# Attention scores: from fp32 products over 64 rows to split fp32r products over 128 rows

**Profile.** The page is one execution under the profiler, slowest core; times in us unless marked ns, Lnnn a source line. Parts: engine busy times, 40 slices in busy tenths (PEclk is TensorE's granted clock), DMA queues, the critical chain, the costliest instruction groups (busy, mean ns, idle before and its releaser), DMA issues.

```text
span 2851.8 us, 50826 instructions
## 1 busy us (share of the span) xinstructions
PE 2780.5 (98%) x17620; PEld 2681.0 (94%) x17620; DVE 1238.7 (43%) x2791; ACT 937.6 (33%) x2360; POOL 1418.6 (50%) x2117
## 2 busy tenths in 40 slices
PE   7999999999999999999999999999999999999997
PEld 6999999999998999999899989998999899899996
DVE  3554355354447011663745174506541654400244
ACT  6345335424434102542422042204220432311343
POOL 1354254344437555666454645564556454455552
PEclk9999999999999999999999999999999999999997
DMA  5322122122124335872112111111121113333676
GB/s 164 117 78 63 55 74 70 59 77 77 50 68 173 99 97 175 277 238 68 46 48 68 51 38 53 61 58 40 51 60 59 38 47 118 118 97 97 205 241 213
DMA packets 370345, 277.16 MB, mean 97 GB/s; under 512 B 14440, under 2 KB 345513, under 8 KB 369065
## 3 DMA queue, kind: packets, MB, share of 16 engines
q1 hardware_dynamic: 308202, 184.69, 21.6%
q10 hardware_dynamic: 61976, 90.33, 9.3%
HBM read 217.19 MB, written 62.10 MB: 98 GB/s over the span
## 4 chain that ended last, share of the span: by engine, by line
PE 87%; DVE 5%; DMA 3%; ACT 2%; issue 1%; ACTq 1%; POOL 0%; POOLq 0%; SPq 0%; DVEq 0%
PE ps L548 54%; PE ps L649 19%; PE ps L587 3%; PE ps L719 3%; PE ps L745 2%; PE ps L732 2%; PE ps L635 2%; DMA raw<-in_b_w_out 1%; DVE xsp L1415 1%; DMA raw<-in_a_w_out 1%; ACTq L875 1%; DMA out_y_prompt<-stg 1%; POOL wsp L467 0%; ACT pt L1175 0%; DVE q L1649 0%
## 5 line engine op out<-in xcount | busy, mean ns | idle before, releaser
L548 PE MATMUL ps<-xsp,wsp 128*128 128x344 f32 (+2 forms) x10080 | 1642.5, 321 | 0.0
L548 PEld LDWEIGHTS ps<-xsp,wsp 128*128 128x128 f32 x10080 | 1586.2, 188 | 39.8 <-issue 37.8
L649 PE MATMUL ps<-xsp,wsp 128*128 128x320 f32 (+1 forms) x4032 | 646.6, 322 | 6.3 <-POOL wsp L467 6.3
L649 PEld LDWEIGHTS ps<-xsp,wsp 128*128 128x128 f32 x4032 | 639.8, 188 | 8.8 <-POOL wsp L467 4.8
L430 POOL CAST wsp<-raw 128x512 fp32r<-128x512 f32 x272 | 219.4, 807 | 671.6 <-PE ps L548 337.7
L435 POOL TENSOR_SCALAR raw<-raw,prm 128x128 f32<-128x128 f32 x640 | 233.5, 382 | 475.7 <-PE ps L548 461.5
L432 POOL TENSOR_TENSOR wsp<-raw,wsp 128x512 fp32r<-128x512 f32 x272 | 410.1, 1508 | 49.6 <-POOL wsp L430 49.6
L1514 DVE TENSOR_TENSOR acc<-acc,stg 128x640 f32<-128x640 f32 (+1 forms) x64 | 73.0, 1141 | 514.3 <-ACT stg L1057 258.1
L467 POOL TENSOR_TENSOR wsp<-raw,wsp 128x512 fp32r<-128x512 f32 x128 | 173.6, 1368 | 133.2 <-ACT wsp L1026 132.7
L905 ACT ACTIVATE raw<-raw,prm 128x128 f32<-128x128 f32 x512 | 158.2, 389 | 244.5 <-DMA raw<-in_a_w_in 139.4
L442 POOL TENSOR_TENSOR wsp<-raw,wsp 128x512 fp32r<-128x512 f32 x160 | 209.5, 1309 | 30.5 <-POOL wsp L439 30.5
(11 more groups left out here) (204 smaller groups left out, 2428.6 us busy)
## 6 DMA issues: line engine op xcount, KB each, us to landing
raw<-in_a_w_out SPq DMA_DIRECT2D x128, 256.0 KB, 2.9
raw<-in_b_w_qg SPq DMA_DIRECT2D x128, 256.0 KB, 2.9
raw<-in_b_w_out SPq DMA_DIRECT2D x128, 256.0 KB, 2.8
raw<-in_a_w_in SPq DMA_DIRECT2D x124, 256.0 KB, 2.8
o_t<-stg ACTq DMA_DIRECT2D x32, 320.0 KB, 2.3
xsp<-o_t ACTq DMA_DIRECT2D x16, 640.0 KB, 5.1
xsp<-x_t ACTq DMA_DIRECT2D x16, 640.0 KB, 7.1
x_t<-rc ACTq DMA_DIRECT2D x8, 1032.0 KB, 4.3
```

The costliest lines, as they stand in the source:

```text
L548: return pe.matmul(ps[:, b0 + g, 0:w], wsp[:, slots[j], wh, k, :], xsp[:, kk, xh, at:at + w], start=(j == 0 and k == 0 and n == 0), stop=( ...
L649: op = pe.matmul(ps[:, b0 + g, 0:w], wsp[:, j, wh, k, :], xsp[:, j * QK + k, xh, at:at + w], start=(j == 0 and k == 0 and n == 0), stop=(j ...
```

**Starting point.**

- median of 3 runs: 2851.92 us
- the profiled execution's own time: 2853.6 us
- its span in the trace: 2851.8 us
- PE busy: 2780.5 us (98%)
- PEld busy: 2681.0 us (94%)
- DVE busy: 1238.7 us (43%)
- ACT busy: 937.6 us (33%)
- POOL busy: 1418.6 us (50%)
- share of PE in the chain that ended last: 87%
- of it L548 (gemm), L719 (scores), L745 (mix): 54%, 3%, 2%
- ACT copy of 64x256, L1179, one of the timeline: 0.38 us
- DVE, two subtractions or sums of 64x128, L1649, of the timeline: 0.57 us
- DVE, one operation of 128x1024, L1695, of the timeline: 1.22 us

**Computes.**

```python
def sink_attend(q, k, v, dist, valid, sinks, table):
    s = jnp.einsum('...qhgd,...khd->...hgqk', q, k).astype(jnp.float32) * (1.0 / math.sqrt(HEAD_DIM))
    s = s + rel_bias(dist, table)
    s = jnp.where(valid, s, NEG_INF)
    sk = sinks.astype(jnp.float32).reshape(N_KV_HEADS, GROUP, 1, 1)
    m = jnp.maximum(jnp.max(s, axis=-1, keepdims=True), sk)
    p = jnp.exp(s - m)
    p = p / (jnp.sum(p, axis=-1, keepdims=True) + jnp.exp(sk - m))
    o = jnp.einsum('...hgqk,...khd->...qhgd', p, v.astype(jnp.float32))
    return o.astype(q.dtype)

def swa_layer(x, k, v, k_past, v_past, g_pre, g_post, w_qg, sinks, w_out, table):
    xn = rmsnorm(x, g_pre)
    q, gate = jnp.split(xn @ w_qg, 2, axis=-1)
    ...
    o = banded_attention(q, k, v, sinks, table)      # sink_attend per block of 128 queries, 256 keys
    y = o.reshape(B, T, ATT_WIDTH) * jax.nn.silu(gate)
    return x + rmsnorm(y @ w_out, g_post)
```

**Modification.** The scores become fp32r products over 128 rows. For each of two heads a ring of four blocks holds the queries, high parts in one half of the rows and low parts in the other (`qa`, `qb`). The keys of one key head are split into a high part (`keh`) and a low part (`kel`), each standing twice, once in each half of the rows. Two products per head, with `keh` and `kel`, add up all four terms. ScalarE makes the high parts (`query_high`, `key_high`), VectorE the low ones (`query_low`, `key_low`). `keh` and `kel` lie where `raw` lies, so the weights of the attention layer, but for the first chunk, land in the low half of `wsp` and are scaled and split there; a load waits until TensorE is done with the quarter. The turned sample keys (`kst`) move into `raw` too, and the first loads of the output weights wait until the last group's sample scores are done.

```diff
+    z = ExitStack()
+    wland = sb("wland", [P, NQ, 2, QK, P], where=z)[:, :, 1]
+    z.close()
     wsp = sb("wsp", [P, NQ, 2, QK, P], F32R)
+    z = ExitStack()
+    keh = sb("keh", [P, SEQ], F32R, where=z)
+    kel = sb("kel", [P, SEQ], F32R, where=z)
+    z.close()
...
-    k2 = sb("k2", [P, NT], where=z)
...
+    qa = sb("qa", [P, 4 * BLK], F32R, where=z)
+    qb = sb("qb", [P, 4 * BLK], F32R, where=z)
...
+    kst = raw[:, 0:2].rearrange("p a b c -> p (a b) c")
...
-                chunk(w, off, b + c * NQ)
+                for n in range(NQ):
+                    sp.wait_ge(S["w_used"], i * 40 + (c * NQ + n - NQ + Q_B + 1 + CREDIT))
+                    sp.dma_start(wland[:, n, :, :], w[:, n * QK:(n + 1) * QK, bass.ds(off, P)]).then_inc(RAW[n], 16)
...
+        sp.wait_ge(S["smp_pe"], 4 * (B_ITERS - 1) + 2)
         first_chunks(w_ob, W_O2, slice(0, NQ))
...
         def group(i, chunks):
+
             for c in chunks:
                 for j in range(NQ):
-                    split(j, i * NBC + c + 1 + loads[j], i * 40 + c * NQ + j - NQ + Q_B, i * 40 + c * NQ + j + 1 + W_O1B,
-                          R_GKV if c < 2 else R_BPRE, j * QK, gained=i * 40 + c * NQ + j + 1)
-
-        with pool.Fori(0, B_ITERS) as i:
+                    n = i * 40 + (c * NQ + j + 1)
+                    hold(pool, RAW[j], (i * NBC + (c + 1 + loads[j])) * 16)
+                    hi, lo, w = wsp[:, j, 0], wsp[:, j, 1], wland[:, j]
+                    for k in range(QK):
+                        row = R_GKV if c < 2 else R_BPRE
+                        op = pool.tensor_scalar(w[:, k], w[:, k], prm[:, j * QK + k, row:row + 1], 1.0, ALU.mult, ALU.mult)
+                    op.then_inc(S["w_gained"], 1)
+                    hold(pool, S["w_gained"], n)
+                    for k in range(QK):
+                        op = pool.tensor_scalar(hi[:, k], w[:, k], 1.0, 1.0, ALU.mult, ALU.mult)
+                    op.then_inc(S["w_hi"], 1)
+                    hold(pool, S["w_hi"], n + W_O1B)
+                    pool.tensor_tensor(lo, w, hi.bitcast(F32), ALU.subtract).then_inc(S["w_split"], 1)
+
+        for j in range(NQ):
+            split(j, loads[j] + 1, j - NQ + Q_B, j + 1 + W_O1B, R_GKV, j * QK, gained=j + 1)
+        group(0, range(1, NBC))
+        with pool.Fori(1, B_ITERS) as i:
             group(i, range(NBC))
         loads = [n + NBC * B_ITERS for n in loads]
         out_phase(loads, Q_O2, W_O2 - 64)
@@ -711,13 +736,15 @@
...
             n = i * 32 + j * NBLK + b
             pe.wait_ge(S["s_read"], n + 1)
-            if b == 0:
-                pe.wait_ge(S["psum_read"], i * NBC + Q_CHUNK[j] + C_B + 3)
-            e, lo = j // 2, max(b - 1, 0) * BLK
-            for hf in range(2):
-                keys, r = (k1 if hf == e else k2), slice(hf * HD, hf * HD + HD)
-                op = pe.matmul(ps[:, bank + hf, (BLK if b == 0 else 0):2 * BLK], q[r, j % 2, b * BLK:(b + 1) * BLK],
-                               keys[r, lo:(b + 1) * BLK], start=True, stop=True)
+            if b % 2 == 0:
+                pe.wait_ge(S["q_lo"], i * 16 + (j * 4 + b // 2 + 1))
+            if b == 0 and j in (0, 2):
+                pe.wait_ge(S["ke_lo"], i * 2 + (j // 2 + 1))
+            lo, ring = max(b - 1, 0) * BLK, slice(b % 4 * BLK, b % 4 * BLK + BLK)
+            for hf, queries in enumerate((qa, qb)):
+                for n, ke in enumerate((keh, kel)):
+                    op = pe.matmul(ps[:, bank + hf, (BLK if b == 0 else 0):2 * BLK], queries[:, ring], ke[:, lo:(b + 1) * BLK],
+                                   start=(n == 0), stop=(n == 1))
             op.then_inc(S["s_done"], 1)
 
...
         def keys_values(i):
-            act.wait_ge(S["psum_read"], i * NBC + C_B + 3)
-            act.activation(k2[0:HD, :], k1[HD:P, :], ACT.Copy)
-            act.activation(k2[HD:P, :], k1[0:HD, :], ACT.Copy)
...
+        def key_high(i, e):
+
+            if e == 0:
+                act.wait_ge(S["psum_read"], i * NBC + C_B + 3)
+                act.wait_ge(S["w_split"], W_B + NQ + CREDIT)
+            else:
+                hold(act, S["s_done"], i * 32 + 16)
+            for half in range(2):
+                op = act.activation(keh[half * HD:half * HD + HD, :], k1[e * HD:e * HD + HD, 0:SEQ], ACT.Copy)
+            op.then_inc(S["ke_hi"], 1)
+
+        def query_high(i, j, p):
+
+            cols, ring = slice(p * 256, p * 256 + 256), slice(p % 2 * 256, p % 2 * 256 + 256)
+            scored = i * 32 + j * NBLK + 2 * p - 2
+            if p == 0:
+                act.wait_ge(S["psum_read"], i * NBC + Q_CHUNK[j] + C_B + 3)
+            if scored > 0:
+                act.wait_ge(S["s_done"], scored)
+            act.activation(qa[0:HD, ring], q[0:HD, j % 2, cols], ACT.Copy)
+            act.activation(qb[HD:P, ring], q[HD:P, j % 2, cols], ACT.Copy).then_inc(S["q_hi"], 1)
+
...
         def attention(i, last):
-            todo = [(16, 0, lambda: keys_values(i))]
+            todo = [(9, 0, lambda: key_high(i, 0)), (16, 0, lambda: keys_values(i)), (41, 0, lambda: key_high(i, 1))]
+            for j in range(4):
+                for p in range(4):
+                    todo.append((ATT_AT[j] * 8 + (0, 0, 2, 4)[p], 0.2 + 0.1 * p, lambda j=j, p=p: query_high(i, j, p)))
...
+        def key_low(i, e):
+
+            dve.wait_ge(S["ke_hi"], i * 2 + (e + 1))
+            rows_e = slice(e * HD, e * HD + HD)
+            for half in range(2):
+                op = dve.tensor_tensor(kel[half * HD:half * HD + HD, :], k1[rows_e, 0:SEQ], keh[rows_e, :].bitcast(F32), ALU.subtract)
+            op.then_inc(S["ke_lo"], 1)
+
+        def query_low(i, j, p):
+
+            cols, ring = slice(p * 256, p * 256 + 256), slice(p % 2 * 256, p % 2 * 256 + 256)
+            dve.wait_ge(S["q_hi"], i * 16 + (j * 4 + p + 1))
+            dve.tensor_tensor(qa[HD:P, ring], q[0:HD, j % 2, cols], qa[0:HD, ring].bitcast(F32), ALU.subtract)
+            dve.tensor_tensor(qb[0:HD, ring], q[HD:P, j % 2, cols], qb[HD:P, ring].bitcast(F32), ALU.subtract).then_inc(S["q_lo"], 1)
+
...
                 op.then_inc(S["smp_q"], 1)
+                query_low(i, j, 0)
+                query_low(i, j, 1)
...
+            todo += [(10, 0, lambda: key_low(i, 0)), (42, 0, lambda: key_low(i, 1))]
+            todo += [(ATT_AT[j] * 8 + p * 2 - 2, 0.5, lambda j=j, p=p: query_low(i, j, p)) for j in range(4) for p in (2, 3)]
```

More of the change, by code:

```diff
@@ L160, in program @@
     kcv = k1[:, 0:SEQ].rearrange("p (b n) -> p b n", n=P)
-    kst = k2[:, 0:SEQ].rearrange("p (b n) -> p b n", n=P)
+    kst = raw[:, 0:2].rearrange("p a b c -> p (a b) c")
     sp_, spT = kvo[0:HD, 0, :], kvo[:, 1, 0:HD]
@@ L180, in program @@
         "b_in1 v_turned v_hi v_lo kv_ready pt_lo o_low kv_out yb_out0 yb_out1 fin_ready fin_turned fin_sb fin_out0 "
-        "fin_out1 ys_out smp_k_in smp_v_in smp_b_in smp_q smp_pe smp_act smp_dve ones_ready b_used w_hi2 x1_hi x1_lo x1_acc").split()}
+        "fin_out1 ys_out smp_k_in smp_v_in smp_b_in smp_q smp_pe smp_act smp_dve ones_ready b_used w_hi2 x1_hi x1_lo x1_acc ke_hi ke_lo q_hi q_lo").split()}
     LAND = [S[f"land_in{i}"] for i in range(NQ)]
@@ L356, in group @@
         def group(i, first):
-            b = i * 40 + W_B
             for c, (what, j) in enumerate(B_CHUNKS):
```

**Effect.** New time over old: 1.0424, so slower.

Four runs of the changed kernel took 2966.39 to 2979.13 us, median 2971.59; the kernel before, on the same chip, took 2851.41. The ratio is 1.0424 [1.0404, 1.0445]: slower by 120 us. The direction was forecast; the size (+37 us) was not, and the range ended at 2915. The profiled execution took 2970.08 us, its span is 2968.3 us, the mean granted clock of TensorE 0.973 (before: 2851.8 us and 0.989).

A forecast was written before the change was run, and what follows sets the result against it. The prediction took TensorE's matmul queue to set the pace where the change acts. Its terms summed as 2852 - 38 + 43 + 12 + 10 + 6 + 10 = 2895 us, taken as 2889 for overlapping waits, range 2858 to 2915.

The forecast's parts named there:

- shorter scores: On TensorE, score records with gaps of 0.81 us become products of 0.55 us: some 0.3 us off each of 128 blocks, 38 us.
- mix waits in slot 4 of each head pair: Two copies, two subtractions and the output follow the exponentials before the mix starts: some 2.7 us lost, 16 times, 43 us.
- waits at the head of the second pair: Where the first pair's tail still runs, waits similar to those in slot 4 cost 12 us in all.
- second key split: The key split in chunk 5 stands ahead of the last outputs and costs 4 times 2.5 us.
- first scores: The first scores wait for low queries in 12 places, 0.5 us each.
- y loads: At the end of the groups, loads of y stand behind the last sample scores: about 10 us before the output projection.
- overlap of the waits: Some of the added waits overlap, so 2889 us is taken instead of the sum of 2895.
- The rival, 2824 us: Splits fit into the slack of ScalarE and VectorE, only y loads cost: 2824 us; faster by over 0.2% had 0.12.

**Why the forecast had the direction right and the size wrong.**

The main cause of the slowdown: the mix on TensorE waits 105.2 us for VectorE's output in the changed kernel and waited 6.4 us before, +98.8 of the 120 us, because the query splits (and for 7.6 us the second key split) stand ahead of that output in the in-order programs of ScalarE and VectorE. The mix is TensorE's product of probabilities and values, and the output VectorE's sum that takes the mix before it out of TensorE's result bank. Moving the splits behind the output, with the work unchanged, took the kernel from 2971.6 to 2861.1 us. The forecast named this chain, link by link; it missed how late the chain starts, and what idling does to the clock.

| term, us | forecast | measured | from |
|---|---|---|---|
| shorter scores | -38 | about -31 | old and new scores, both with one VectorE step moved |
| mix waits in slot 4 of each head pair | +43 | +67 | 12 waits of 4.54 to 5.08, 4 of 2.76 to 2.85 |
| waits at the head of the second pair | +12 | +26.5 | 4 x (3.56 to 3.97) and 4 x (2.74 to 2.86) |
| second key split | +10 | +7.6 | 4 waits of 1.9 |
| first scores | +6 | +6.7 | 12 waits, 4.3 + 2.4 |
| y loads | +10 | +5.9 | waits of 12.0 against 6.1 |
| overlap of the waits | -6 | 0 | none seen |
| TensorE's clock | 0 | about +31 | waits filled with products: 2971.6 to 2941.0 |

- **Shorter scores, 0.3 us off each block.** Right in kind, a little too large; by its own rows (0.81 - 0.55 us) it is 0.26 us, 33 us in all. The scores alone shrank by more, from 0.81 us with their gaps to 0.46, but a slot in which TensorE waits for nothing went from 4.58 us to 4.30. What is left over the whole kernel shows where the order lets it: with VectorE's low parts of the probabilities made one slot later, the old scores took 2851.1 us and the new ones, with the query splits behind the first four blocks left out, 2837.6; the latter still waited 12.1 us more for the mix and 5.1 us more for the output projection. 13.5 + 12.1 + 5.1 = 30.7 us, 0.24 us a block.
- **Slot 4 of each head pair, 16 waits of 2.7 us.** This step failed by its size: 12 of the 16 were 4.54 to 5.08 us. The chain of copies, subtractions and output was sized well (2.17 us estimated, 2.56 measured), but its start was read off another slot of the kernel before, as if the exponentials came at the same place: 0.64 us after TensorE is ready. In the 12 long waits they came 2.04 to 2.71 us after it. The split in slot 2 sits ahead of VectorE's next softmax step and holds it to 1.65 to 1.93 us after the exponentials, where 0.03 us is usual, and the lag is carried two blocks on. In the second pair, where TensorE waits in slot 2 as well, the exponentials of slot 4 came 0.36 to 0.37 us after TensorE and the wait was 2.76 to 2.85 us, the size forecast. With the split of slot 2 left out, in the first head pair of the kernel with the later query splits left out, they came 0.54 us after it and not 2.08. With the split of slot 2 alone moved one slot on they came 1.33 us after it there, but two subtractions took 1.0 us longer each beside one of GpSimd's, and the waits stayed at 4.43 to 4.78 us. So the lag rests on these traces; no run's time isolates it.
- **Head of the second pair, 12 us.** Too small, in a term given without its working: two waits a group, 3.56 to 3.97 and 2.74 to 2.86 us, where 3 us a group were forecast. At the first of them four subtractions, those of the first four blocks, stand ahead of the output. With the splits of the later blocks moved it stayed at 3.58 to 3.89 us and the second was gone; with all splits moved no wait of the mix was over 1.9 us. Which link the forecast had too short stays open.
- **Clock, no term.** The sum priced waits as idle time only. Behind a wait of 4.64 us 18 weight loads took 4.30 us instead of 2.81, a part of them at the lower of TensorE's two levels (1.2 and 2.4 GHz); the mean granted clock over the attention layer's windows fell from 0.99 to 1.00 down to 0.94 to 0.97. With TensorE kept at work during the same waits by products of zero weights the clock returned to 0.99 to 1.00, and 30.6 us with it. The Trainium skill, "TensorE: Matmul & The Clock Gate", section "What's actually happening", has the clock at 2.4 GHz when TensorE is busy and at 1.2 when it has been idle. The trace agrees (2.81 and 4.30 us, part of the latter at the full level).
- **y loads, 10 us.** The issue moved behind the sample scores as forecast, but it cost 5.9 us. That fits the last of the four loads, which was issued 7.9 us after the sample scores began in the kernel before, too: only the other three lost their lead.
- **The rival, 2824 us, by which the splits fit into the slack of ScalarE and VectorE.** It was wrong for this order. But with the splits moved into that slack, the low parts of the probabilities made one slot later and the y loads freed, all the same work ran in 2838.8 us, ratio 0.9956 [0.9942, 0.9970] to the kernel before. Engines busy 45% and 34% of the span had room; it was the place that lacked it.

The measured parts add up: 98.8 + 6.7 + 5.9 + 31 - 31 = 111 of the 116.5 us between the two profiled spans. Some 5 us are not assigned.

Why a free hand-over alone gave nothing (2850.5 us with nearly all query splits left out, 2861.1 with all splits moved) is the second finding. VectorE read the next scores only behind the low parts of the turned probabilities. So a ring of mix, transposes of the probabilities, ScalarE's copy of them, low parts, scores read, output and next mix took 4.37 us in slot 4 of the first head pair (the next slot 4.29), and the mix still waited 27.7 us in all. VectorE idles for the exponentials, up to 1.26 us a slot. With the low parts moved into that time, and nothing else changed, the kernel with the splits left out went from 2850.5 to 2837.6 us and the mix's waits from 27.7 to 18.0; the kernel with all splits moved went from 2861.1 to 2838.8 us, about 5 us of it from freeing the y loads. In the kernel before, the same move gave nothing (2851.1 us), and moving the output step out of that time made it slower: 2863.9 us.

**What to carry to other kernels.**

Before pricing a step that is put into an engine's fixed order, follow the loop that runs through it: a delay in one slot moves the start of the same chain in later slots, so reading each slot's slack off the old trace undersizes the waits. Add a term for TensorE's clock to every wait of some microseconds; here 98.8 us of waits brought about 31 us more. When a shorter product gains nothing, look for the ring that bounds the slot next, and put work that is not in it into the time in which an engine of the ring idles.

**What the hardware showed that was not expected.**

GpSimd holds VectorE. The kernel before, timeline: an operation of 128x2, in 0.16 us and in 1.29 us, and what ran beside the latter.

```profile
2386.72 0.16 DVE L1628 TENSOR_TENSOR mx<-mx,nsk 128x2 f32<-128x2 f32 x1
...
2391.31 1.29 POOL L442 TENSOR_TENSOR wsp<-raw,wsp 128x512 fp32r<-128x512 f32 x1 [0.18 <-POOL wsp L439]
2391.33 1.29 DVE L1628 TENSOR_TENSOR mx<-mx,nsk 128x2 f32<-128x2 f32 x1
```

The small operation ends when GpSimd's does, and with one query split moved a subtraction of 0.42 us took 1.44. The Trainium skill, "SBUF — State Buffer", section "Who interferes with whom", says that a VectorE instruction with two inputs in SBUF contends with a GpSimd instruction that reads SBUF, and that the shared ports are an exclusive lock. The traces agree, and the price in these rows is up to 1.1 us an instruction. No run here took GpSimd's subtractions away, so their total cost stays open.

TensorE's clock fell behind single waits in a kernel that is otherwise busy. Behind each of the 12 waits of 4.54 to 5.08 us the first product of the mix took 0.52 to 0.55 us; behind the other 12 of 2.74 to 3.97 us it took 0.36 in eight places and 0.41 to 0.55 in four. The granted clock was 0.94 over 218 us with 28 us of idle time, and 1.00 with the same waits filled by products of zero weights.
